# A transformer layer: x tiles loaded ahead, separate output staging, an eighth PSUM bank in the pool

### Which function is being tuned?

```python
def reference(x, c, ada_w, ada_b, norm1_g, ffn1_w_gate, ffn1_w_up, ffn1_w_down,
              norm2_g, w_in, forget_bias, conv_w, group_norm_g, w_out,
              norm3_g, ffn2_w_gate, ffn2_w_up, ffn2_w_down, final_g):
    mod = jax.nn.silu(c) @ ada_w + ada_b            # (8, 9*1024)
    (sh1, sc1, g1, sh2, sc2, g2, sh3, sc3, g3) = jnp.split(mod, 9, axis=-1)
    h = modulate(rmsnorm(x, norm1_g), sh1, sc1)
    x = x + 0.5 * g1[:, None, :] * swiglu(h, ffn1_w_gate, ffn1_w_up, ffn1_w_down)   # D_FF = 2816
    h = modulate(rmsnorm(x, norm2_g), sh2, sc2)
    x = x + g2[:, None, :] * hybrid_mixer(h, w_in, forget_bias, conv_w, group_norm_g, w_out)
    h = modulate(rmsnorm(x, norm3_g), sh3, sc3)
    x = x + 0.5 * g3[:, None, :] * swiglu(h, ffn2_w_gate, ffn2_w_up, ffn2_w_down)
    return rmsnorm(x, final_g)
```

### Which lines change?

The ring `stage` has two buffers in place of three, and outputs get a ring of their own, `ostage`, with two buffers of half the width; each half row tile is stored by its own DMA. The first two x tiles of the next block are loaded ahead of the second feed-forward. The PSUM bank that was kept for unused dummy matmuls joins the pool. In attention ScalarE copies a finished head's result to SBUF, the bank is released, and VectorE's reciprocal and product read the copy. In the in-projection one group norm is kept pending.

```diff
-        stage = Ring([sb(f"stage{i}", [128, D], F32) for i in range(3)])
+        stage = Ring([sb(f"stage{i}", [128, D], F32) for i in range(2)])
+        ostage = Ring([sb(f"ostage{i}", [128, 512], F32) for i in range(2)])
...
-        PP = PsumPool(pbanks[0:7])
-        pdummy = pbanks[7]
-        R_dummy = Res(excl=True)
+        PP = PsumPool(pbanks)
...
         def mod_vec(v):
             accs = [ftmp.get(), ftmp.get()]
             for kc in range(8):
-                k = ada_i[0] % 3
+                k = ada_i[0] % 2
...
+        xq = []
+        PREF = {}
+
+        def prefetch_x(i, tts):
+            for tt in tts:
                 (stg, Rs) = stage.get()
                 r0 = (4 * i + tt) * 128
                 SC.dma("sync", ch_x[tt % 2], stg[:], x_d[r0:r0 + 128, :], writes=[Rs])
+                xq.append((stg, Rs))
+
+        def load_block(i):
+            for tt in range(4):
+                if not xq:
+                    prefetch_x(i, [tt])
+                (stg, Rs) = xq.pop(0)
...
                     (pC, RpC), (pX, RpX), (pB, RpB) = outs
-                    gn_flush()
+                    gn_flush(keep=1)
...
                 if kb == nkb - 1:
                     d0 = 64 - b0
+                    (osb, Rosb) = ftmp.get()
+                    SC.op("scalar", lambda e, osb=osb, po=po: e.copy(osb[:], po[:]), reads=[Rpo], writes=[Rosb])
+                    PP.release((po, Rpo))
                     (rc, Rrc) = ftmp.get()
-                    SC.op("vector", lambda e, rc=rc, po=po, b0=b0, d0=d0: e.reciprocal(
-                        rc[b0:b0 + 64, :], po[d0:d0 + 64, :]), reads=[Rpo], writes=[Rrc])
-                    SC.op("vector", lambda e, onp=onp, po=po, rc=rc, b0=b0: e.tensor_tensor(
-                        onp[b0:b0 + 64, :], po[b0:b0 + 64, :], rc[b0:b0 + 64, :], ALU.mult),
-                        reads=[Rpo, Rrc], writes=[Ronp])
-                    PP.release((po, Rpo))
+                    SC.op("vector", lambda e, rc=rc, osb=osb, b0=b0, d0=d0: e.reciprocal(
+                        rc[b0:b0 + 64, :], osb[d0:d0 + 64, :]), reads=[Rosb], writes=[Rrc])
+                    SC.op("vector", lambda e, onp=onp, osb=osb, rc=rc, b0=b0: e.tensor_tensor(
+                        onp[b0:b0 + 64, :], osb[b0:b0 + 64, :], rc[b0:b0 + 64, :], ALU.mult),
+                        reads=[Rosb, Rrc], writes=[Ronp])
...
             for tt in range(4):
-                (stg, Rs) = stage.get()
+                r0 = (4 * i + tt) * 128
                 for half in range(2):
+                    (stg, Rs) = ostage.get()
                     (pt, Rpt) = PP.alloc()
...
-                r0 = (4 * i + tt) * 128
-                o = SC.dma("gpsimd", ch_out[tt % 2], out_d[r0:r0 + 128, :], stg[:], reads=[Rs])
-                store_ops.append(o)
+                    o = SC.dma("gpsimd", ch_out[half], out_d[r0:r0 + 128, half * 512:(half + 1) * 512], stg[:],
+                               reads=[Rs])
+                    store_ops.append(o)
...
                 out_proj()
+            if i + 1 < nblocks:
+                prefetch_x(i + 1, [0, 1])
             if upto >= 3:
                 norm_mod(2)
                 ffn(1, 2)
```

More of the change, by code:

```diff
@@ L436, in shcol @@
             return modc[:, 3 * l * 8 + dc:3 * l * 8 + dc + 1]
-        def load_block(i):
-            for tt in range(4):
+        xq = []
+        PREF = {}
+        def prefetch_x(i, tts):
+            for tt in tts:
                 (stg, Rs) = stage.get()
@@ L726, in attention @@
                     reads=[R_V[kb], Rpt], writes=[Rpo])
-                if WARM:
-                    SC.op("tensor", lambda e: e.matmul(pdummy[:], ident_b[:], hT[:, 0, :], start=True, stop=True),
-                          reads=[R_const], writes=[R_dummy])
                 if kb == nkb - 1:
                     d0 = 64 - b0
+                    (osb, Rosb) = ftmp.get()
+                    SC.op("scalar", lambda e, osb=osb, po=po: e.copy(osb[:], po[:]), reads=[Rpo], writes=[Rosb])
+                    PP.release((po, Rpo))
                     (rc, Rrc) = ftmp.get()
-                    SC.op("vector", lambda e, rc=rc, po=po, b0=b0, d0=d0: e.reciprocal(
-                        rc[b0:b0 + 64, :], po[d0:d0 + 64, :]), reads=[Rpo], writes=[Rrc])
-                    SC.op("vector", lambda e, onp=onp, po=po, rc=rc, b0=b0: e.tensor_tensor(
-                        onp[b0:b0 + 64, :], po[b0:b0 + 64, :], rc[b0:b0 + 64, :], ALU.mult),
-                        reads=[Rpo, Rrc], writes=[Ronp])
-                    PP.release((po, Rpo))
+                    SC.op("vector", lambda e, rc=rc, osb=osb, b0=b0, d0=d0: e.reciprocal(
[3 more added lines that the diff above has]
+                        reads=[Rosb, Rrc], writes=[Ronp])
                     if half == 1:
@@ L777, in final_store @@
                     if half == 0:
-                        SC.op("scalar", lambda e, stg=stg, pt=pt: e.copy(stg[:, 0:512], pt[:]),
+                        SC.op("scalar", lambda e, stg=stg, pt=pt: e.copy(stg[:], pt[:]),
                               reads=[Rpt], writes=[Rs])
                     else:
-                        SC.op("vector", lambda e, stg=stg, pt=pt: e.tensor_copy(stg[:, 512:1024], pt[:]),
+                        SC.op("vector", lambda e, stg=stg, pt=pt: e.tensor_copy(stg[:], pt[:]),
                               reads=[Rpt], writes=[Rs])
                     PP.release((pt, Rpt))
-                r0 = (4 * i + tt) * 128
-                o = SC.dma("gpsimd", ch_out[tt % 2], out_d[r0:r0 + 128, :], stg[:], reads=[Rs])
-                store_ops.append(o)
+                    o = SC.dma("gpsimd", ch_out[half], out_d[r0:r0 + 128, half * 512:(half + 1) * 512], stg[:],
+                               reads=[Rs])
+                    store_ops.append(o)
         setup()
```

### What does the profiler show before the change?

One profiled execution on the slowest core, in us unless ns is written; L12 is line 12 of the kernel. 1 busy time (PEld: TensorE's weight loads), 2 busy tenths in 40 slices (PEclk: granted clock), 3 DMA queues, 4 the chain that ended last, 5 costly groups with the idle time before them and its releaser, 6 DMA issues.

```text
span 4340.2 us, 46862 instructions; the slowest of 8 cores (4279.3 to 4340.2 us)
## 1 busy us (share of the span) xinstructions
PE 3379.3 (78%) x14416; PEld 1488.5 (34%) x14416; DVE 1270.5 (29%) x1735; ACT 1495.1 (34%) x2563; POOL 113.8 (3%) x145
## 2 busy tenths in 40 slices
PE   1461759885989598977988688977989779897788
PEld 1221324442433233432433233432334323343233
DVE  3223342234223322233223222232322223222122
ACT  1000331234123522255123732157222672226831
POOL 2110110000000000000000000000000000000000
PEclk9675869897989798998989898988989989899777
DMA  9999993430444033411343023420334103341023
GB/s 172 184 187 188 180 133 121 160 122 20 136 136 131 15 116 123 141 59 39 121 161 116 1 88 131 149 71 1 117 129 134 59 1 117 129 133 59 1 72 103
DMA packets 234206, 461.50 MB, mean 106 GB/s; under 512 B 60912, under 2 KB 122352, under 8 KB 233968
## 3 DMA queue, kind: packets, MB, share of 16 engines
q1 hardware_dynamic: 121392, 398.72, 29.3%
q0 software_dynamic: 112576, 59.79, 11.3%
HBM read 484.68 MB, written 59.79 MB: 125 GB/s over the span
## 4 chain that ended last, share of the span: by engine, by line
PE 70%; DVE 10%; DMA 10%; ACT 6%; issue 4%; DVEq 0%; ACTq 0%; another core or an unknown queue 0%; SPq 0%; POOL 0%; POOLq 0%
PE pb L502 15%; PE pb L506 14%; PE pb L523 14%; PE pb L723 8%; PE pb L689 6%; DMA stage<-ada_w 5%; DVE ftmp L733 5%; PE pb L751 3%; PE pb L570 3%; PE pb L609 3%; DMA stage<-x 2%; DMA out<-stage 1%; PE pb L467 1%; DVE gsrc L735 1%; ACT btmp L718 1%
## 5 line engine op out<-in xcount | busy, mean ns | idle before, releaser
L502 PE MATMUL pb<-hT,wsl 128*128 128x512 bf16 x2816 | 719.0, 392 | 62.6 <-ACT hT L485 54.6
L510 ACT ACTIVATE btmp<-pb 128x512 bf16<-128x512 f32 x352 | 210.2, 597 | 1429.3 <-PE pb L502 1429.2
L506 PE MATMUL pb<-hT,wsl 128*128 128x512 bf16 x2816 | 693.2, 391 | 5.8 <-DMA wsl<-su 5.7
L718 ACT ACTIVATE btmp<-pb,biasT 128x512 bf16<-128x512 f32 (+3 forms) x1152 | 651.0, 689 | 128.2 <-PE pb L689 76.5
L723 PE MATMUL pb<-btmp,Vc 128*128 128x512 bf16 (+3 forms) x1152 | 490.1, 426 | 216.7 <-ACT btmp L718 210.3
L523 PE MATMUL pb<-actT,wsl 128*128 128x512 bf16 x2816 | 629.3, 386 | 7.4 <-DMA wsl<-sd 6.4
L689 PE MATMUL pb<-qT,KT 128*128 128x512 bf16 (+3 forms) x1152 | 477.8, 425 | 98.4 <-DVE gsrc L735 98.4
L513 DVE TENSOR_TENSOR actT<-pb,btmp 128x512 bf16<-128x512 f32 x352 | 243.4, 691 | 1024.0 <-PE pb L506 1024.0
L502 PEld LDWEIGHTS pb<-hT,wsl 128*128 128x128 bf16 x2816 | 278.9, 99 | 448.2 <-issue 153.4
L506 PEld LDWEIGHTS pb<-hT,wsl 128*128 128x128 bf16 x2816 | 281.9, 100 | 357.3 <-issue 56.2
L523 PEld LDWEIGHTS pb<-actT,wsl 128*128 128x128 bf16 x2816 | 279.2, 99 | 352.0 <-issue 46.4
(11 more groups left out here) (94 smaller groups left out, 1894.0 us busy)
## 6 DMA issues: line engine op xcount, KB each, us to landing
wsl<-sg SPq DMA_DIRECT2D x176, 512.0 KB, 4.4
wsl<-su SPq DMA_DIRECT2D x176, 512.0 KB, 3.5
wsl<-sd SPq DMA_DIRECT2D x128, 384.0 KB, 3.4
wsl<-sin SPq DMA_DIRECT2D x88, 512.0 KB, 4.4
wsl<-sd SPq DMA_DIRECT2D x128, 320.0 KB, 2.9
stage<-ada_w SPq DMA_DIRECT2D x72, 512.0 KB, 10.7
stage<-x SPq DMA_DIRECT2D x32, 512.0 KB, 5.5
wsl<-sout SPq DMA_DIRECT2D x32, 512.0 KB, 3.6
```

The lines of the kernel that those rows point to most:

```text
L502: SC.op("tensor", lambda e, pg=pg, gv=gv, kc=kc, s0=s0: e.matmul(pg[:], gv[:, kc, s0:s0 + 128], hT[:, kc, :], start=(kc == 0), stop=(kc == ...
L506: SC.op("tensor", lambda e, pu=pu, uv=uv, kc=kc, s0=s0: e.matmul(pu[:], uv[:, kc, s0:s0 + 128], hT[:, kc, :], start=(kc == 0), stop=(kc == ...
L510: SC.op("scalar", lambda e, sl=sl, pg=pg: e.activation(sl[:], pg[:], AF.Silu), reads=[Rpg], writes=[Rsl])
L718: SC.op("scalar", lambda e, pt=pt, ps=ps, n0=n0, kb=kb, h=h: e.activation(pt[:, n0:TB], ps[:, n0:TB], AF.Exp, bias=biasT[:, kb, h:h + 1], ...
```

### What were the times without the change?

| what | value |
|---|---|
| measured time, median of 2 runs | 4423.98 us (4313.19 to 4534.76) |
| time of the profiled execution | 4342.03 us |
| span of its slowest core (core 6) | 4340.2 us |
| spans of the 8 cores | 4279.3 to 4340.2 us |
| busy: TensorE, ScalarE, VectorE | 3379.3, 1495.1, 1270.5 us |
| shares of the chain that ended last: TensorE, VectorE, DMA, ScalarE | 70%, 10%, 10%, 6% |

### Faster or slower?

Change in run time: +2.1%.

The changed kernel took 4410.96 us (median of 11 runs, lowest 4401.21) against 4325.65 us before (median of 10, lowest 4313.19). The ratio is 1.0208, with a 95% interval of 1.0192 to 1.0225: slower by 2.1%, about 90 us; whether by more than 2%, the interval leaves open. Some executions of either kernel ran with the cores of one die, or of both, at a lower clock and took up to 4822.73 us; ratios leave them out, and the medians of the others are 4407.9 and 4317.6 us. The profiled execution took 4401.89 us, with spans of 4374.6 to 4400.0 us on the eight cores.

The account below looks back on a forecast made before the run. The kernel was taken as a serial chain on TensorE with gaps, and the gaps opened and closed were counted: 105 - 65 + 24 - 20 - 45 + 6 = +5 us on the profiled 4342 us; forecast 4345 us, range 4250 to 4440.

Parts of the forecast that it names:

- no change: Whole kernel: time within 2% of before, chance 0.59; faster by over 2% had 0.18.
- The loads of the modulation weights: At the start: with two buffers some 5.6 us a load, 1.5 us more on 72 loads, about +105 us.
- The block boundary: Between blocks: two x tiles already there save about 6.5 us, seven times, -45 us.
- Attention: Heads: the copy frees the PSUM bank early, -65 us net; on odd heads it lengthens the chain, +24 us.
- The in-projection: In-projection: keeping one group norm pending removes its part of a 72.9 us wait, about -20 us.
- The end: Very end of the kernel: half-size staging with two buffers paces the stores, about +6 us.
- The route named for the slower side: Landings do not shrink, early loads are exposed, copy stalls attention fully: 4450 us; slower by over 2% had 0.23.

### Why was the prediction wrong?

4345 us was forecast, in a range of 4250 to 4440 us, with "no change" the likeliest; the kernel took about 4410 us. That lies inside the range, but the forecast change was +5 us and the measured one about +90 us, slower by 2.1%. The main cause is the third buffer for the loads of the modulation weights (`ada_w`), which the change took away. With that buffer alone put back the kernel was faster than before, by 0.9% (ratio 0.9912), and with that buffer alone taken from the kernel before it took 4462.35 us, 143 to 151 us more.

- **The loads of the modulation weights, forecast +105 us, measured +147 us** (last vector done at 588.4 us, before 441.8). The forecast said that a load would hardly land sooner with two in flight than with three. That was right (medians of 10.8 and 10.7 us), but the term was mis-sized. A buffer came round in 12.3 us; over three buffers that is 4.1 us a load, and over two 6.15 us; 2.05 us on 72 loads is 148 us. The forecast took 5.6 us a load, as if a turn would fall to 11.2 us, and the rows that it had did not bear that out: the x loads it leaned on had landed in 10.1 to 10.5 us, beside 10.6 to 10.8 for these loads.
- **The block boundary, forecast -45 us, measured -10 us** (114.7 to 105.0 us over seven boundaries). The forecast expected two x tiles loaded ahead to save 6.5 us at each boundary. This step failed in its reasoning: it counted the pacing of the stores by two half-width staging buffers as a cost of 6 us at the very end alone. The output copies stand ahead of the x copies on ScalarE and VectorE and hold the banks that the x transposes need, so the same pacing acts at each boundary. With seven staging buffers and eight store channels the boundaries took 78.9 us, which is -36 us, and the kernel 4369.42 us. The -10 us itself is no firmer than a few us: the same boundary code took 107.4 and 119.6 us in two other kernels.
- **Attention, forecast -65 + 24 = -41 us, measured -53 us** in blocks 1 to 7 (944.3 to 891.1 us) and +5 us between attention and the output projection (38.9 to 43.5), which the forecast had counted in. Right in kind. The forecast said that copying a finished head out of PSUM frees its bank for the next score matmul and costs time in ScalarE's order. The wait for the held bank, 98.4 us, went to nothing, and the wait of the product with V rose from 210.3 to 266.1 us; with the copy alone left out it was 206.5 us, so the copy makes that rise. The two waits are 43 us net, where the forecast had 65. Without the copy, with the eighth bank kept, attention took 923.4 us: the copy carries 32 us of the 53. What the forecast did not have is that TensorE's busy time there fell too, by about 12 us (663.4 to 651.7, median of six cores), at a granted clock of 0.84 to 0.85 in place of 0.79 to 0.82.
- **The in-projection, forecast -20 us, measured about -8 us** in blocks 1 to 7 (416.4 to 408.7 us). The forecast said that keeping one group norm pending removes TensorE's waits for it. They went, 27.6 us in these blocks, but TensorE's busy time rose by 16 us, at a granted clock of 0.84 to 0.87 in place of 0.91 to 0.93. The forecast took the removed wait as time won. Block 0 was 4 us shorter too (62.4 to 58.1), but a kernel with the in-projection of before had 59.5 us there, so that is not put down to the change.
- **The end, forecast +6 us, measured +8 us** (8.3 to 16.8 us). Right.

The weight loads missed by 42 us, the boundary by 35 and the in-projection by 12, all to the same side; attention with the stretch behind it gave 8 us more than forecast. That explains the difference between +5 and about +88 us in the traces. The forecast's level was off by only 65 us, partly by luck: it started from a profiled execution of 4342 us, 24 us above the 4317.6 us that the ratio compares with. The route named for the slower side, landings that do not shrink at all, is what happened. Its 4450 us also had the copy stall attention, which got shorter; with 148 in place of 105 us and all its other terms kept, the forecast's own sum would have given +48 us.

### What carries over to other kernels?

Where a ring's buffer turns around in a fixed time, a load costs that time divided by the number of buffers: read the turn from the chain and divide it, and discount nothing unless a row shows a shorter landing with less in flight. Here, while the conversions kept the DMA engines busy, two loads in flight landed no sooner than three, and the other queue took the share. Early inputs bring only as much as the output copies ahead of them in the same engines' order let through, so look at who holds the staging buffers and PSUM banks in between. A wait of TensorE that is removed is not all won: here 27.6 us of waits gave 8 us in one stage, and 43 us gave 53 in another, as the granted clock fell in the first and rose in the second. A ring that three users share has to be sized for the one on the critical path, here one that runs only in the first 13% of the time.

### What was not expected of the hardware?

The landing of a 512 KB load beside the conversions took the same time with two in flight as with three: medians of 10.8 and 10.7 us, and 10.1 us with the third buffer put back. It took 4.5 us with the conversions held off. Why the conversions set it, and not the number in flight, was not separated further.

Closing TensorE's stops moved the granted clock in both directions. In attention, where stops of about 3 us at every second head went away, it was 0.87 on all eight cores in block 5, against 0.79 to 0.84 before and 0.84 with the copy left out. In the in-projection of blocks 1 to 7, where two stops of 1.9 us a block went away, it fell from between 0.91 and 0.93 to between 0.84 and 0.87, and the same matmuls took 16 us more of busy time. All three kernels with the in-projection of before lie in the first range, and all four with the changed one between 0.84 and 0.88. No run shows what makes the difference between the two stages.

A half-width store landed in 2.3 us at the end of the kernel, a full-width one in 2.9 us: halving the bytes took only 0.6 us off. At the boundaries, beside the x and weight loads, half-width stores took up to 8.2 us.
